# Interleaving a recurrence's right-side products with the first-level factor products of the next chunk

## The diff under test

At a seam that has both a chunk before and a new one, TensorE issues for each pair of units (one of the chunk before, one of the new chunk) the right side's two crossing products, two factor products and the right side's two accumulating products in turn, head pair by head pair. The waits for the factor operands stand ahead of the block. ScalarE evicts Q and G in the matching order.

```diff
@@ wkv_scalar
-                for u, d, c, img, first in before:
+                for i in range(2):
                     for g in range(2):
-                        t = tile(act, f"Q{u}.{g}")
-                        did(A_, act.activation(QB[d][:, 4 * g:4 * g + 4, :], pairs(t), ACT.Copy).then_inc(scalar_done, 1), f"free.Q{u}.{g}")
-                for un in now:
-                    factor(un, 1)
+                        for u, d, c, img, first in before[i:i + 1]:
+                            t = tile(act, f"Q{u}.{g}")
+                            did(A_, act.activation(QB[d][:, 4 * g:4 * g + 4, :], pairs(t), ACT.Copy).then_inc(scalar_done, 1), f"free.Q{u}.{g}")
+                        for un in now[i:i + 1]:
+                            factor(un, 1, (g,))
@@ wkv_tensor
+            def right_side_and_factor(pair, news):
+
+                for (u, d, c, img, first), (un, dn, _, _, _) in zip(pair, news):
+                    ar, sc, sv = AR[(u // 2) % 2][d], SC[u // 2 % 2][d], SV[u // 2 % 2][d]
+                    if later(pe, f"lv{u}"):
+                        pe.wait_ge(*at(f"lv{u}"))
+                    for step in [f"ka{u}", f"zn{u - 2}" if u >= 2 else "z0"]:
+                        if later(pe, step):
+                            pe.wait_ge(*at(step))
+                    if later(pe, f"nm{un}.1"):
+                        pe.wait_ge(*at(f"nm{un}.1"))
+                    for g in range(2):
+                        b = bank(pe, f"Q{u}.{g}")
+                        f = bank(pe, f"G{un}.1.{g}")
+                        if later(pe, f"xt{un}.0.{g}"):
+                            pe.wait_ge(*at(f"xt{un}.0.{g}"))
+                        for j in range(4 * g, 4 * g + 4):
+                            o = slice((j % 4) * CH, (j % 4) * CH + CH)
+                            for q in range(2):
+                                pe.matmul(b[rows(1 - q), o], ar[rows(q), j, 0, :], ZS[d][rows(q), j, :], start=True, stop=False)
+                            for q in range(2):
+                                fac = pe.matmul(f[rows(q), o], NM[dn][1][rows(q), j, :], XT[dn][rows(q), j, :],
+                                                start=True, stop=True)
+                            if j == 4 * g + 3:
+                                did(T_, fac.then_inc(tensor_done, 1), f"G{un}.1.{g}")
+                            for q in range(2):
+                                ins = pe.matmul(b[rows(1 - q), o], sc[rows(q), 2 * j, 0:CH],
+                                                sv[q][rows(q), j, :], start=False, stop=True)
+                        did(T_, ins.then_inc(tensor_done, 1), f"Q{u}.{g}")
@@ the loop over chunks in wkv_tensor
-                right_side(before)
-                factor(now, 1)
+                if before and now:
+                    right_side_and_factor(before, now)
+                elif before:
+                    right_side(before)
+                else:
+                    factor(now, 1)
                 solve(before)
                 update(now, 1)
```

More of the change, by code:

```diff
@@ L2001, in wkv_scalar, with factor @@
         def wkv_scalar(act):
-            def factor(un, l):
+            def factor(un, l, groups=(0, 1)):
                 u, d, c, img, first = un
-                for g in range(2):
+                for g in groups:
                     t = tile(act, f"G{u}.{l}.{g}")
```

## The computation

```python
def wkv_scan(r, decay, k, v, a_vec, b_vec, s0, reverse):
    def step(s, inp):
        r_t, w_t, k_t, v_t, a_t, b_t = inp
        sa = jnp.einsum('bhvk,bhk->bhv', s, a_t)
        s = s * w_t[:, :, None, :] + sa[..., None] * b_t[:, :, None, :] + v_t[..., None] * k_t[:, :, None, :]
        return s, jnp.einsum('bhvk,bhk->bhv', s, r_t)
    ...
for d in range(N_DIRS):
    reverse = d == 1
    dec_c, k_c, a_c = dirs_c[d]
    yc_d, s_ctx = wkv_scan(r_c, dec_c, k_c, vh_c, -kk_c, kk_c * a_c, s0, reverse)
    dec_x, k_x, a_x = dirs_x[d]
    yx_d, _ = wkv_scan(r_x, dec_x, k_x, vh_x, -kk_x, kk_x * a_x, s_ctx, reverse)
```

## Where the time went without the edit

| | |
|---|---|
| time, median of 3 runs (lowest to highest) | 3689.31 us (3689.25 to 3692.75) |
| the profiled execution: its own time, its span | 3690.83 us, 3689.0 us |
| mean granted TensorE clock | 0.98 of full speed |
| TensorE matmul busy over the span | 3437.3 us (93%) |
| VectorE, ScalarE, GpSimd busy over the span | 40%, 30%, 9% |
| recurrence, 1317 to 1800 us: TensorE matmul busy | 437.69 of 483.00 us |
| same stretch: VectorE, ScalarE, GpSimd busy | 345.83, 240.66, 208.29 us |

### One profiled run, no edit

One profiled execution on the slowest core, in us unless ns is written; L12 is line 12 of the kernel. 1 busy time (PEld: TensorE's weight loads), 2 busy tenths in 40 slices (PEclk: granted clock), 3 DMA queues, 4 the chain that ended last, 5 costly groups with the idle time before them and its releaser, 6 DMA issues.

```text
span 3689.0 us, 64299 instructions
## 1 busy us (share of the span) xinstructions
PE 3437.3 (93%) x28700; PEld 2264.5 (61%) x28700; DVE 1475.1 (40%) x2584; ACT 1100.6 (30%) x2075; POOL 320.7 (9%) x264
## 2 busy tenths in 40 slices
PE   6999999999899999999778887899999999999998
PEld 4555344335558588888443332266888876878886
DVE  2133001013642277777540000157753435674343
ACT  3121111113442255544210000144532323543131
POOL 0001000000100234443110000001000001000000
PEclk9999999999799999999989999999999999999999
DMA  8237988996434334332528999920243312133320
GB/s 343 92 138 277 375 333 330 380 346 247 159 121 155 108 81 97 74 72 50 183 108 368 421 414 421 420 83 28 65 148 95 99 41 76 41 126 103 91 91 23
DMA packets 340516, 666.55 MB, mean 181 GB/s; under 512 B 156600, under 2 KB 250296, under 8 KB 284944
## 3 DMA queue, kind: packets, MB, share of 16 engines
q1 hardware_dynamic: 330128, 633.14, 47.8%
q10 hardware_dynamic: 6912, 18.88, 1.4%
q0 software_dynamic: 3200, 10.42, 0.8%
HBM read 630.92 MB, written 31.46 MB: 180 GB/s over the span
## 4 chain that ended last, share of the span: by engine, by line
PE 76%; DVE 10%; DMA 8%; ACT 3%; POOL 2%; issue 1%; SPq 0%; DVEq 0%; ACTq 0%; POOLq 0%
PE ps L1074 14%; PE ps L1079 5%; DMA ring<-in_moe_wu 4%; PE ps L716 4%; PE ps L3205 3%; PE ps L3204 3%; PE ps L3203 3%; PE ps L3221 3%; PE ps L3222 3%; PE ps L3220 3%; PE ps L632 3%; PE ps L633 3%; PE ps L634 2%; PE ps L1509 2%; PE ps L1534 2%; POOL ring L1899 2%
## 5 line engine op out<-in xcount | busy, mean ns | idle before, releaser
L1074 PE MATMUL ps<-ring,H 128*64 128x512 f32 x2016 | 482.8, 600 | 43.4 <-DMA ring<-in_moe_wu 33.0
L1185 DVE TENSOR_TENSOR scr<-ps,scr 128x512 f32<-128x512 f32 x32 | 22.1, 692 | 901.0 <-PE ps L1079 495.6
L1074 PEld LDWEIGHTS ps<-ring,H 128*64 128x64 f32 x2016 | 147.2, 137 | 321.9 <-issue 230.1
L1074 PE MATMUL ps<-ring,scr 128*64 128x512 f32 x1016 | 246.2, 601 | 31.2 <-DMA ring<-in_moe_wd 27.2
L3185 DVE TENSOR_TENSOR ring_rounded<-ring,scr_rounded 128x2048 fp32r<-128x2048 f32 x64 | 146.7, 2293 | 216.6 <-ACT scr_rounded L3178 216.3
L3220 PE MATMUL ps<-scr_rounded,ring_rounded 128*128 128x512 f32 x512 | 201.8, 394 | 1.6 <-DVE ring_rounded L3185 1.6
L3203 PE MATMUL ps<-scr_rounded,ring_rounded 128*128 128x512 f32 x512 | 202.8, 396 | 0.0
L3205 PE MATMUL ps<-scr_rounded 128*128 128x512 f32 x512 | 202.6, 396 | 0.0
L3222 PE MATMUL ps<-scr_rounded 128*128 128x512 f32 x512 | 202.4, 395 | 0.0
L3204 PE MATMUL ps<-H_rounded,scr_rounded 128*128 128x512 f32 x512 | 202.3, 395 | 0.0
L3178 ACT ACTIVATE scr_rounded<-ring 128x2048 fp32r<-128x2048 f32 x64 | 122.2, 1909 | 242.7 <-PE ps L3222 242.7
(11 more groups left out here) (524 smaller groups left out, 6793.2 us busy)
## 6 DMA issues: line engine op xcount, KB each, us to landing
ring<-in_moe_wu SPq DMA_DIRECT2D x128, 1024.0 KB, 9.2
ring<-in_moe_wd SPq DMA_DIRECT2D x127, 1024.0 KB, 9.5
ring<-in_moe_wg SPq DMA_DIRECT2D x124, 1024.0 KB, 9.2
ring<-in_mlp_w SPq DMA_DIRECT2D x64, 1024.0 KB, 5.4
ring<-in_ada_w SPq DMA_DIRECT2D x48, 1024.0 KB, 10.5
ring<-in_w_in SPq DMA_DIRECT2D x14, 1024.0 KB, 5.3
ring<-in_w_out SPq DMA_DIRECT2D x8, 1024.0 KB, 5.2
st_kka<-scr ACTq DMA_DIRECT2D x16, 384.0 KB, 3.5
```

What stands on the lines that cost most here:

```text
L1074: ins = pe.matmul(bx[64 * n:64 * n + 64, :], stat_x(k), w[:, k % 4, :], start=k == 0, stop=k == KT - 1)
```

## A guess before measuring

The prediction took the serial chunk loop as the bound, with VectorE's transpose releasing each seam; 0.95 us more work behind it at 11 seams adds 10.4 us, giving 3700 us, range 3695 to 3711 us.

## On the chip

Change in run time: +0.62%.

The changed kernel takes 3714.95 us (3713.7 to 3715.3, four runs) against 3691.03 us of the kernel before, measured beside it: 24 us slower; the ratio of the means is 1.0062 with a 95% interval of 1.0045 to 1.0080. The profiled execution took 3715.05 us, its span 3713.2 us, 24.2 us over the span before.

The account below looks back on a forecast made before the run.

Parts of the forecast that it names:

- What limits the seam, and in which direction the time goes: At the seam: VectorE's transpose for the second unit sets an unmoved release, 64 right-side matmuls move behind it; slower, chance 0.83.
- How fast the interleaved block runs: Second unit's block behind the wait: factor products overlap, so 96 matmuls last as long as 64 right-side ones, 1.9 us.
- The added work per seam: Between the transpose's release and the solve: 0.95 us more per chunk, 10.4 us over 11 seams.
- that the lengthened idle time is free: Ahead of the second unit's transpose: the first unit's block ends early and only lengthens TensorE's idle time, no cost counted.
- the range's upper end, 3711 us: Seam block if overlap is not sustained: 96 matmuls in 2.83 us, 1.9 us more per chunk, 3710 us; range to 3711.

## Looking back

### Why the prediction was wrong

**The cause.** The change made the kernel 24 us slower because it put the second unit's right side behind the wait for VectorE's transpose. That costs in two ways. Its 64 matmuls now lie between the transpose and the solve, on the path that sets the end; and the idle time ahead of the transpose, 0.35 us at the seam looked at, grew to 3.16 us, after which TensorE's granted clock fell from 1.00 to 0.52 and made most of the block and half of the solve run at about half speed. Over ten seams of the recurrence the changed kernel lost 21.25 us (432.49 against 411.24 us). With the idle time filled by 20 long matmuls per seam, whose results are not used, the clock held and the same stretch took 418.62 us, so 7.4 us are the added work and 13.9 us the clock. At the one seam where the changed kernel itself kept the clock, its solve started 1.74 us behind the release, as at the filled seams, and not 2.14 to 3.11 us as at the other ten. With the second unit's right side put back ahead of the wait, the first unit still interleaved, the loss was gone: 3690.59 us, ratio 0.9997 (0.9983 to 1.0012).

**What limits the seam, and in which direction the time goes: right.** The prediction said that the second unit's transpose, not TensorE's own work, releases the seam, that the release would stay where it was, and that the new order puts work behind it. The release came 8.00 us behind the start of TensorE's last chunk products ahead of the seam, as against 8.01 us before. With the order of the waits alone, nothing interleaved, the kernel took 3711.23 us, ratio 1.0053 (1.0034 to 1.0071).

**How fast the interleaved block runs: right, on thin evidence.** The prediction took it from a few matmuls where right side and factor products meet in the kernel before, and expected the block of 96 to last as long as its 64 right-side matmuls, 1.9 us. It read there one matmul of each line per 0.06 us, which in sum is no more than the right side's one per 29.5 ns. Twice the rate stands in the full timeline, where each line (L2142 the factor product, L2180 the right side's second product) starts two matmuls at 1517.30 us:

```profile
1517.30 0.22 PE L2142 MATMUL ps<-scr,ring 64*64 64x64 f32 x1
1517.30 0.22 PE L2180 MATMUL ps<-scr 64*64 64x64 f32 x1
1517.30 0.22 PE L2142 MATMUL ps<-scr,ring 64*64 64x64 f32 x1
1517.30 0.22 PE L2180 MATMUL ps<-scr 64*64 64x64 f32 x1
```

The first unit's block took 1.86 us. The Trainium skill, TensorEngine Tiling (Array Packing), section "Tiling Modes", says that different tiles of the array can load weights and multiply in parallel; the trace agrees, with 19 ns per matmul instead of 29.5 ns when straight and crossing 64x64 products are mixed.

**The added work per seam: right in kind, somewhat too large.** Predicted were 0.95 us at 11 seams, 10.4 us. With the clock held by the 20 long matmuls, the solve started 0.79 us later behind the release than before (1.74 against 0.95 us), since it begins beside the last right-side products, and ten seams cost 7.4 us; that kernel as a whole took 3697.66 us, ratio 1.0020 (1.0010 to 1.0029).

**What failed: that the lengthened idle time is free.** The prediction saw that the first unit's block "ends early and only lengthens the idle time", and went on to price everything behind the release at full clock. The word "only" was the mistake. The traces show idle time and clock together, in the order of the idle time ahead of the second unit's transpose:

| kernel | idle time, us | seams at which the clock was low behind the wait |
|---|---|---|
| before | 0.35 to 0.66 | none of the ten waits that the trace shows |
| idle time filled with 20 long matmuls | about 1.0, none at two seams | 0 of 11 |
| first unit alone interleaved | 1.23 to 1.27, less or none at three seams | 0 of 11 |
| waits moved, nothing interleaved | 2.3 | 5 of 11 |
| the change | 3.1 to 3.2, once 1.78 | 10 of 11 (not at the 1.78) |

With the waits moved and nothing interleaved, the solve started 2.69 us behind the wait where the clock held and 3.97 to 4.11 us where it fell. So the range's upper end, 3711 us, priced a block without any overlap and not a block at half clock, a cost that the prediction did not have in its sum at all. The Trainium skill, TensorE: Matmul & The Clock Gate, section "Part 1: The HAM clock gate", calls the slow clock the default, says that activity lifts it, and lists two states, 1.2 and 2.4 GHz. The traces agree on the two levels: the granted clock is 0.50 or 1.00 in stretches that lie clear of a change.

**The interleaving worked against itself.** It shortens the first unit's part ahead of the wait, where time is free, and so makes the idle time longer (3.16 us against 2.3 us with the plain order behind the same waits). What it saves behind the wait does not show in the time: 3714.95 us with it, where the clock was low behind the wait at 10 seams, 3711.23 us without, where it was low at 5; the ratios' intervals overlap.

### What to carry to other kernels

When work is merged into one block, the block waits for the latest of its operands: work that used to fill the time ahead of a wait moves behind it, and a faster block ahead of the wait saves nothing. Idle time of TensorE is not free merely because another engine sets the release: look at the granted clock behind it, and price what follows at half speed where the idle time grows. Busy totals of the page cannot show this; read the time from release to the next step, at one seam, in both traces.

### What the runs showed of the hardware

- Filling TensorE's idle time with 88 matmuls of 64 columns per seam kept the clock up behind the waits but brought 12.3 us of idle times of up to 1.5 us for which the trace names no releaser; with 20 matmuls of 256 columns 0.2 us of them was left over the same ten seams, and the kernel was 16 us faster (3697.66 against 3713.54 us, beside the kernel before at 3691.16 and 3692.08 us). Such idle times are not bound to the filling: the kernel with the first unit alone interleaved has 3.9 us of them over its ten seams, the kernel before 0.5 us. That TensorE's instructions arrive too late is a guess that no run tests. The Trainium skill, Runtime: NRT & Kernel Launch, section "Instruction fetch mechanics", says that an engine's instructions are fetched in blocks of 16 KiB by a DMA queue of their own, and that the cost is mostly hidden; the instruction queue on the profile page moved 3.82 MB with the 88 matmuls against 3.70 MB in the kernel before, and the idle times, if they are the fetch, were not hidden.
- The starts of the interleaved block's matmuls are not all in the program's order. Eight factor matmuls, those of two head pairs, have started in the first unit's block when two more start at 1523.32 us. So these two are the third head pair's, and yet they start ahead of the right side's matmuls at 1523.36 us (second head pair) and 1523.41 us (third), which the program issues first. The Trainium skill, TensorE: Matmul & The Clock Gate, section "Part 3: Packing small matmuls — row/col tiling", says that matmuls start and end in program order; for these 64x64 tiles the measured starts decide.
- The clock also fell where no long wait stood. In the kernel before it did so once over the ten seams: it was 0.50 from 1354.44 to 1357.85 us, after idle times of 1.05 us (up to 1349.55 us) and 0.51 us (up to 1352.14 us). With the idle time filled it fell in the first unit's block at one seam (88 short matmuls) and at two (20 long ones). No run explains these falls.
